# Issuing the DRAM casts of the second MLP's slabs at the end of the first scan, behind the casts of the output projection's slabs

**Profiler page.** One profiled execution on the slowest core, in us unless ns is written; L12 is line 12 of the kernel. 1 busy time (PEld: TensorE's weight loads), 2 busy tenths in 40 slices (PEclk: granted clock), 3 DMA queues, 4 the chain that ended last, 5 costly groups with the idle time before them and its releaser, 6 DMA issues.

```text
span 3933.3 us, 53455 instructions; the slowest of 8 cores (3907.3 to 3933.3 us)
## 1 busy us (share of the span) xinstructions
PE 2856.8 (73%) x17510; PEld 1692.1 (43%) x17510; DVE 1525.7 (39%) x3931; ACT 969.7 (25%) x1882; POOL 929.2 (24%) x1149
## 2 busy tenths in 40 slices
PE   4677555465978985869799776788996859757456
PEld 2333244253433463634344654444354734355325
DVE  2221035244323254542432545324335543345544
ACT  2121112122322141321332322313322323113211
POOL 1513046324002034420110434102015340003120
PEclk7889777686988996979799888898997869887557
DMA  8889999970333440414334331244340404384554
GB/s 281 274 271 324 303 314 217 126 222 11 139 107 129 152 149 30 143 43 150 118 118 137 121 112 61 97 134 160 125 167 36 172 1 152 131 300 158 167 179 164
DMA packets 118202, 609.06 MB, mean 155 GB/s; under 512 B 10046, under 2 KB 43070, under 8 KB 52431
## 3 DMA queue, kind: packets, MB, share of 16 engines
q1 hardware_dynamic: 109586, 559.19, 42.5%
q0 software_dynamic: 8352, 46.45, 6.1%
HBM read 546.57 MB, written 92.59 MB: 162 GB/s over the span
## 4 chain that ended last, share of the span: by engine, by line
PE 46%; DMA 16%; DVE 15%; POOL 9%; issue 7%; ACT 5%; another core or an unknown queue 1%; SPq 1%; DVEq 0%; POOLq 0%; ACTq 0%
PE bank L880 11%; PE bank L887 10%; DMA sb_arena<-w_all 5%; PE bank L1351 3%; PE bank L968 3%; DVE sb_arena L1014 3%; PE bank L760 3%; PE bank L783 3%; DVE sb_arena L1030 2%; PE bank L769 2%; DMA sb_wslot<-wsc 2%; POOL sb_arena L1330 2%; PE bank L1099 2%; DMA sb_wslot<-w_all 2%; DMA sb_wslot<-w_ada 2%
## 5 line engine op out<-in xcount | busy, mean ns | idle before, releaser
L880 PE MATMUL bank<-sb_h_fm,sb_wslot 128*128 128x512 bf16 (+1 forms) x2560 | 517.2, 363 | 73.7 <-ACT sb_h_fm L673 36.8
L887 PE MATMUL bank<-sb_arena,sb_wslot 128*128 128x512 bf16 (+1 forms) x2560 | 478.9, 348 | 28.9 <-POOL sb_wslot L438 17.9
L1052 POOL TENSOR_SCALAR sb_arena<-sb_identb,sb_pfmt 128x128 bf16<-128x128 bf16 x576 | 212.4, 381 | 954.6 <-ACT sb_h_fm L673 501.9
L880 PEld LDWEIGHTS bank<-sb_h_fm,sb_wslot 128*128 128x128 bf16 x2560 | 238.4, 101 | 351.6 <-issue 130.0
L887 PEld LDWEIGHTS bank<-sb_arena,sb_wslot 128*128 128x128 bf16 x2560 | 229.5, 98 | 276.9 <-issue 38.8
L723 DVE SCALAR_TENSOR_TENSOR sb_x_fm<-bank,sb_modT,sb_x_fm 128x512 f32<-128x512 f32 (+1 forms) x160 | 103.0, 644 | 625.2 <-PE bank L887 411.3
L908 DVE SCALAR_TENSOR_TENSOR sb_arena<-bank,sb_arena 128x512 bf16<-128x512 f32 (+1 forms) x320 | 195.8, 612 | 327.8 <-ACT sb_arena L895 327.4
L975 PE MATMUL bank<-sb_h_fm,sb_wslot 128*128 128x256 bf16 (+1 forms) x2304 | 291.9, 272 | 4.5 <-POOL sb_wslot L438 4.5
L642 ACT ACTIVATE sb_arena<-sb_x_fm 128x512 bf16<-128x512 f32 (+1 forms) x200 | 93.9, 551 | 693.8 <-DVE sb_x_fm L723 621.8
L895 ACT ACTIVATE sb_arena<-bank 128x512 f32<-128x512 f32 (+1 forms) x320 | 170.5, 533 | 359.2 <-PE bank L880 358.5
L975 PEld LDWEIGHTS bank<-sb_h_fm,sb_wslot 128*128 128x128 bf16 x2304 | 219.5, 99 | 32.8 <-issue 4.8
(11 more groups left out here) (187 smaller groups left out, 4231.1 us busy)
## 6 DMA issues: line engine op xcount, KB each, us to landing
sb_wslot<-wsc SPq DMA_DIRECT2D x320, 1024.0 KB, 5.4
sb_arena<-w_all SPq DMA_DIRECT2D x56, 1024.0 KB, 14.2
sb_wslot<-w_ada SPq DMA_DIRECT2D x48, 1024.0 KB, 16.5
wsc<-sb_wslot SPq DMA_DIRECT2D x44, 1024.0 KB, 16.0
sb_wslot<-w_all SPq DMA_DIRECT2D x32, 1024.0 KB, 14.5
wsc<-w_all POOLq DMA_DIRECT2D x8, 2048.0 KB, 99.7
sb_arena<-xin SPq DMA_DIRECT2D x17, 512.0 KB, 5.7
y_out<-sb_arena POOLq DMA_DIRECT2D x17, 512.0 KB, 4.4
```

What stands on the lines that cost most here:

```text
L880: i = P.matmul(banks[bk][:, 0:T], lhsT=sv[:, j % 4, kc, :], rhs=h_fm[:, kc, 0:T], start=(kc == 0), stop=(kc == KC - 1))
L887: i = P.matmul(banks[bk][:, 0:T], lhsT=sv[:, kc, :], rhs=hid[:, kc, 0:T], start=(kc == 0), stop=(kc == 31))
L1052: i = G.tensor_scalar(out=m.dg[:, j % 2, k, :], in0=identb[:], scalar1=pfm[:, PF_CW + k * 32 + j:PF_CW + k * 32 + j + 1], scalar2=1.0, op0 ...
```

**Old kernel.**

| | before |
|---|---|
| median of the runs | 3932.84 us |
| the profiled execution, its own time | 3934.89 us |
| its span on the slowest core | 3933.3 us |
| TensorE busy | 2856.8 us (73%) |
| mean busy share of DMA engines, first 9 of 40 slices | 0.8 to 0.9 |
| DMA casts, count and median time from issue to landing | 8, 99.7 us |

**Task.**

```python
def mamba2_mixer(h, conv_state, ssm_state, w_in, ...):
    zxbcdt = h @ w_in                      # input projection: z, then x, B, C, then dt
    ...                                    # conv of width 4, silu, softplus
    y, new_ssm = ssd_scan(xs, dt, a, bm, cm, ssm_state)     # chunks of 128 tokens, one after the other
    y = (y + xs * d_skip) * jax.nn.silu(z)
    yg = rms_norm(y, norm_g)               # in 8 groups
    return yg @ w_out, new_conv, new_ssm   # output projection

def sq_relu_mlp(h, w1, w2):
    return jnp.square(jax.nn.relu(h @ w1)) @ w2
```

**Change tried.** The call that issues the eight casts moves within GpSimd's program for the first half of the first block: from ahead of the two scan chunks, behind fill 41, to behind fills 42 and 43, which themselves stand behind the chunks. The casts, their order and what waits for them stay as they are.

```diff
                 pool_mproj(b, half, m)
                 if (b, half) == (0, 0):
                     pool_fill(41, 42)
-                    pool_cast([7, 8])
                 for ci in range(hn):
...
                 if (b, half) == (0, 0):
                     pool_fill(42, 44)
+                    pool_cast([7, 8])
```

**After the run.** Slower: a run takes 2.4% more time than it did.

| | before | after |
|---|---|---|
| median | 3934.09 us | 4028.19 us |
| ratio to before, undisturbed executions | | 1.0236, interval 1.0213 to 1.026 |
| the profiled execution, its own time | 3934.89 us | 4023.43 us |
| its span on the slowest core | 3933.3 us (core 2) | 4021.9 us (core 7) |
| mean granted clock on that core | 0.820 | 0.812 |

The kernel became 2.36% slower, by 94.1 us. The second last row of the table holds it: between the two profiled cores that stretch is 94.3 us longer, and each of the eight cores compared with itself has it 90.7 to 94.2 us longer. What follows is as long as before. That it is 2961.0 us on both profiled cores is partly chance, as it is 2949 to 2962 us on the eight cores before and 2944 to 2961 us after. The two spans differ by 88.6 us only, since core 2 before came to fill 42 at 737.0 us and core 7 after at 731.2.

The account below looks back on a forecast made before the run. Up to the second half's input projection the prediction took transfers, slowed by the casts, to bound the kernel. It summed 3933 + 90 lost - 5 for the clock = about 4018 us, range 3970 to 4045.

Parts of the forecast that it names:

- The cause that it named: First block, between scan halves: while the eight casts run, 125 GB/s land instead of 300 and SyncE's transfers starve.
- the price of one store: Ahead of the second input projection's slab loads: the store of slab 43 at 40 us per MB, landing near 785.
- the clock term: After TensorE's idle time: a higher granted clock may bring a little back, 5 us off in the sum.
- The wait for fill 43 goes, 25 us.: First half's output projection: fill 43 waits for the projection alone, done near 745 instead of 769.3, gaining 25 us.
- The casts take 170 us from 745 on, to about 915.: Behind fill 43: the casts' 170 us now run from 745 to about 915, beside the second input projection's loads.
- SyncE's transfers take about 40 us per MB beside them.: SyncE's store and slab loads beside the casts: 40 us per MB, estimated from the two old waits.
- The store lands near 785, the first slab near 825, then 865 and 905.: Second half's input projection: store of slab 43, then three slabs, 40 us apart; the rest streams once the casts end.
- From 915 one z slab and eight more, to about 962, 90 us lost.: Second input projection's end: fourth z slab 4.2 us, eight more 42 us, to 962 against 871; some 90 us lost.
- A little may come back by a higher granted clock: After TensorE's idle time: a higher clock gives a little back, entered as minus 5 us in the sum.
- The rival: Second input projection: slab loads get their share beside casts, waits of 25.0 and 36.9 us vanish, 3871 us; no chance given.

**Why the prediction was right, and where its steps were off.**

Forecast were 4018 us (3970 to 4045) and slower by over 2% as the likeliest; measured are 4028.2 us and a ratio of 1.0236 (1.0213 to 1.026). The cause that it named is the one that the runs show; two steps on the way were wrong, the price of one store and the clock term. Fills 42 and 43 are GpSimd's casts of the last two slabs of the first output projection; a slab is 1 MB in bf16.

**The main cause, shown.** The eight DRAM-to-DRAM casts keep the 16 DMA engines full for some 170 us. Before, 100 of these lay beside the first half's scan, which waits for no transfer. After, they all lie beside the slab loads of the second half's input projection, on which TensorE waits. With the casts left out the kernel took 3870 to 3875 us (ratio 0.9848), so they cost about 60 us in the old place and about 153 us in the new one. With them issued behind that projection, beside the second scan, which waits for no transfer either, the ratio was 0.9911. With four of the eight in the old place it was 1.0066 instead of 1.0236.

The same stretch, from the start of fill 42 to the last matmuls of the second input projection, accounts for the time in these kernels (each profile's slowest core; ratios are to runs of the kernel before that were taken beside, 3932 us, and 3921 us for the last two rows):

| kernel | stretch, us | against before, us | ratio to before |
|---|---|---|---|
| before | 134.1 | | 1 |
| after | 228.4 | +94.3 | 1.0236 (+93 us) |
| casts left out | 76.5 | -57.6 | 0.9848 (-60 us) |
| casts behind that projection | 76.1 | -58.0 | 0.9911 (-35 us; a new wait of 23.2 us stands in the second MLP) |
| four casts at each place | 151.1 | +17.0 | 1.0066 (+26 us, interval +10 to +41; six of eight runs +13 to +17) |
| copies instead of casts | 177.3 | +43.2 | 1.0104 (+41 us) |
| casts in 64 small DMAs | 189.2 | +55.1 | 1.0131 (+51 us) |
| slab loads in half rows | 229.0 | +94.9 | 1.0268 (+105 us, interval +75 to +136) |

**"The wait for fill 43 goes, 25 us."** Right. Fills 42 and 43 stand back to back in 7.40 us, and the output projection has no wait for a transfer. The 25 us are those of the profiled core: on the eight cores before, this wait was 5.6 to 25.0 us, and together with the wait for the first slab behind it 61.0 to 64.0.

**"The casts take 170 us from 745 on, to about 915."** Right: issued at 738.6, the longest landing 171.2 us after its issue, with the last wait for a slab ending at 914.6.

**"SyncE's transfers take about 40 us per MB beside them."** Right in size, 37.5 us measured. The prediction gave no mechanism for it. The runs showed one: each DMA engine takes a packet of the casts and a packet of SyncE in turn. In four kernels the packets of the two queues were even while both had work, whatever their bytes: 607 to 610 in the kernel after, 560 to 560 with the slab loads in half rows, 1825 to 1829 with the casts in 64 small DMAs, 333 to 334 with copies in place of the casts. How many turns a slab takes is read from the kernel after, 700 to 1010 us (packets, bytes; then q0, the casts, and q1, SyncE):

```profile
DMA packets 3533, 37.91 MB, mean 122 GB/s; under 512 B 448, under 2 KB 448, under 8 KB 448
q0 software_dynamic: 640, 16.78, 47.0%
q1 hardware_dynamic: 2880, 20.97, 23.2%
...
sb_wslot<-wsc SPq DMA_DIRECT2D x18, 1024.0 KB, 37.2
wsc<-w_all POOLq DMA_DIRECT2D x8, 2048.0 KB, 99.6
wsc<-sb_wslot SPq DMA_DIRECT2D x2, 1024.0 KB, 9.1
```

SyncE's 20 DMAs took 2880 packets, nine for each DMA on each of the 16 engines; the 8 casts took 640, five each. The packets under 512 B are 448, as many as one for each of the 28 DMAs on each engine. So a slab is nine turns, eight rows of 8 KB and one small packet. Nine turns of 16 x 160 / 610 = 4.2 us (16 engines, 160 us of window, 610 packets) make 37.8 us (measured 37.5). With the casts in small pieces nine of 16 x 175 / 1829 = 1.53 us make 13.8 us (measured 13.9); with loads in half rows eighteen of 16 x 140 / 560 = 4.0 us make 72 us (measured 70.3). These products only turn the counts of each window into times, and agree by their making. What bears the mechanism is that the counts are even, and that for half rows 70 us a slab was expected before the run and 70.3 measured. The Trainium skill, "DMA: Bandwidth & Descriptors", section "Queues, rings and completion order", has this as its rule: an engine goes round the queues that have work and "drains a whole packet (≈9-17 descriptors typical, spec ceiling ≤64) from one row's ring before switching". The trace agrees on the turns. Of the size it shows, beside the small packet, four packets of 32.8 KB written (eight rows of 4 KB) for a cast on each engine, and one row of 8 KB in each of a slab load's.

**"The store lands near 785, the first slab near 825, then 865 and 905."** Wrong by one slab. The slabs were in at 787.1, 824.6, 861.8 and 899.5. The step that failed gave SyncE's store of slab 43, issued just ahead of the slab loads, a full 40 us beside the casts; from the first slab load's issue at 739.1 to its landing at 787.1 there are 48 us for both. The two stores landed 9.1 us after their issue (median), the one of slab 43 after 11.0 us: in 735 to 745 us SyncE's queue moved 270 packets, 2.07 MB, and the casts' queue one, so this store was nearly through when the casts' packets began. It cost the sum little, as the loads behind the fourth slab stream only when the casts end, and TensorE needs 4 to 5 us for a slab.

**"From 915 one z slab and eight more, to about 962, 90 us lost."** (The first four slabs of the input projection give z.) Nearly: from 914.6 eight slabs, with the last matmuls at 959.6, on a core that was 5.8 us earlier at fill 42. The stretch is 94.3 us longer.

**"A little may come back by a higher granted clock", 5 us in the sum.** Wrong in sign; the prediction gave no working for the 5 us. While TensorE stood idle its granted clock was 0.50, which is the lower level of 1.2 GHz, and 0.67 in the slices with one slab's matmuls. A slab of the z projection took 5.2 us instead of 4.2, but that is hidden in the waits: on the eight cores these matmuls took 5.0 to 6.5 us, and the slabs came 36.2 to 38.4 us apart all the same. What the low clock cost stands behind the last wait: the eight slabs from 914.6 on took 45.0 us, with 0.94 granted, where the same eight took 42.5 us before (828.6 to 871.1, 1.00 granted), so 2.6 us. Later nothing came back that shows: from the second half's output projection to the end both profiles have 2961.0 us, and the mean of the eight cores is 2.5 us shorter after, with the cores up to 17 us apart. Of the 10 us between 4018 and 4028, 5 are this term; 4 are the loss itself, 94 us instead of 90, with the 2.6 us in it; and the median before was 3934 and not 3933.

**The rival** of the prediction, slab loads with their share beside the casts so that both waits vanish (3871 us), did not come: with the casts left out the kernel took 3870 to 3875 us, with them 4028. Loads do get an even share beside the casts, but of packets and not of time: 0.49 of 4.2 us.

**What to carry to other kernels.**

A large background transfer belongs beside a stretch that waits for no transfer, and all of its duration has to fit there: look for the windows in which the DMA share is near zero, not for the latest point at which its result is still in time. When it has to run beside loads that are waited for, compare packets and not bytes: a queue with large or slow packets takes the engines for their length at every turn, so cutting the background transfer into small DMAs moves the share, and so do the rows of the urgent one. Here the same casts in eighths brought a slab in 13.9 instead of 37.5 us, and halving the rows of the loads brought one in 70.3. Small pieces did not make up for the place: the kernel with them was still 1.3% slower than before.

**What the runs showed of the hardware that was not expected.**

- Casting from DRAM to DRAM is slow in itself: with the casts beside the second scan and almost no other transfer (815 to 900 us, 29 packets of SyncE) 9.34 MB written in 85 us are 110 GB/s, with the engines 100% in its packets, where SyncE's loads moved around 320 GB/s. Twice as many bytes are read as written. Plain copies of the same written bytes, with half as many read, took 110 us beside the loads instead of 170; whether it is the reading or the conversion that costs the rest, no run separates.
- A packet of the copies and one of the casts hold an engine for nearly the same time on average, 3.9 and 3.73 us, with 44 and 26 KB written. By the counts a copy is three packets on each engine, one of them small, and a cast five, one of them small.
- Eight times as many DMAs kept GpSimd issuing for 31.2 us instead of 4.3, and made packets of 8.2 KB on average instead of 26, more than three times as many in all (2048 against 640), not eight.
